# Requests for token rows one tile sooner, and the first weight pair rounded ahead of the first turned rows

**Profile.** How to read it: one execution, slowest core, us unless ns; L and a number is a source line. 1 busy time by engine, 2 the same in 40 slices (tenths; PEclk the granted TensorE clock), 3 DMA queues, 4 the chain that set the end, 5 groups by cost and what they waited for, 6 DMA issues and landing times. The chain is left out here.

```text
span 4121.2 us, 43612 instructions
## 1 busy us (share of the span) xinstructions
PE 3603.9 (87%) x15862; PEld 2455.6 (60%) x15862; DVE 2839.6 (69%) x5099; ACT 849.6 (21%) x1666; POOL 876.7 (21%) x828
## 2 busy tenths in 40 slices
PE   8999998778778777777999998967788999999998
PEld 6778775223223222223677776756657777877876
DVE  7563668788878878866654567666657557757775
ACT  2111122111111111101211235226642212411000
POOL 2010014444434444432000012124420000100000
PEclk9999999999999999999999998988899999999999
DMA  7323238999999999997333322247752233222321
GB/s 286 135 92 108 99 106 334 421 423 423 423 424 423 422 420 405 423 419 289 117 98 98 126 71 87 103 167 295 295 211 72 73 100 102 84 94 94 100 87 69
DMA packets 201793, 888.06 MB, mean 215 GB/s; under 512 B 22078, under 2 KB 27087, under 8 KB 125427
## 3 DMA queue, kind: packets, MB, share of 16 engines
q0 software_dynamic: 91152, 653.49, 39.0%
q1 hardware_dynamic: 105536, 223.50, 16.4%
q10 hardware_dynamic: 4900, 8.42, 0.6%
HBM read 866.40 MB, written 26.81 MB: 217 GB/s over the span
## 5 line engine op out<-in xcount | busy, mean ns | idle before, releaser
L176 PE MATMUL psum<-ring_high,h_features 128*128 128x512 f32 x1128 | 459.2, 407 | 29.7 <-PEq L48 14.4
L130 DVE CAST ring_high<-ring_raw 128x2048 fp32r<-128x2048 f32 (+2 forms) x163 | 187.8, 1152 | 416.4 <-PE psum L178 340.7
L178 PE MATMUL psum<-ring_high,h_features 128*128 128x512 f32 x1128 | 445.5, 395 | 0.0
L177 PE MATMUL psum<-ring_low,h_features 128*128 128x512 f32 x1128 | 445.1, 395 | 0.0
L1769 PE MATMUL psum<-slots_ring,evacuation_tmp 128*128 128x512 f32 x672 | 333.4, 620 | 91.3 <-DVE evacuation_tmp L1863 91.3
L176 PE MATMUL psum<-h_features,ring_high 128*128 128x512 f32 (+3 forms) x888 | 349.0, 393 | 11.2 <-DVE ring_low L132 3.8
L132 DVE TENSOR_TENSOR ring_low<-ring_raw,ring_high 128x2048 fp32r<-128x2048 f32 (+2 forms) x163 | 349.4, 2144 | 12.2
L178 PE MATMUL psum<-h_features,ring_low 128*128 128x512 f32 (+3 forms) x888 | 345.7, 389 | 0.0
L177 PE MATMUL psum<-h_features,ring_high 128*128 128x512 f32 (+3 forms) x888 | 345.6, 389 | 0.0
L1985 ACT ACTIVATE weight<-score 128x1 f32<-128x1 f32 x512 | 103.6, 203 | 1124.7 <-DVE score L1870 1124.5
L1769 PE MATMUL psum<-slots_features,evacuation_tmp 128*128 128x512 f32 x504 | 251.9, 624 | 63.4 <-DVE evacuation_tmp L1863 63.2
(11 more groups left out here) (697 smaller groups left out, 7053.8 us busy)
## 6 DMA issues: line engine op xcount, KB each, us to landing
ring_raw<-in_w_in SPq DMA_DIRECT2D x94, 1024.0 KB, 5.3
ring_raw<-in_w_up_pairs SPq DMA_DIRECT2D x20, 1024.0 KB, 5.1
ada_ring<-in_w_ada POOLq DMA_DIRECT2D x16, 1024.0 KB, 5.6
ring_raw<-in_w_out SPq DMA_DIRECT2D x12, 1024.0 KB, 5.0
moe_results<-rows_out SPq DMA_DIRECT2D x23, 512.0 KB, 2.9
ring_raw<-in_w_down SPq DMA_DIRECT2D x10, 1024.0 KB, 4.8
ada_ring<-in_w_ada SPq DMA_DIRECT2D x8, 1024.0 KB, 10.4
ring_raw<-in_peer_w_q SPq DMA_DIRECT2D x8, 1024.0 KB, 5.2
```

The lines of the kernel that those rows point to most:

```text
L130: nc.vector.tensor_copy(high, whole)
L176: nc.tensor.matmul(out, a[0], b[0], start=start, stop=False)
L177: nc.tensor.matmul(out, a[0], b[1], start=False, stop=False)
L178: return nc.tensor.matmul(out, a[1], b[0], start=False, stop=stop)
```

**Old kernel.**

| | before |
|---|---|
| time of the profiled execution | 4122.9 us |
| its span | 4121.2 us |
| TensorE busy over the span | 3603.9 us (87%) |
| VectorE busy over the span | 2839.6 us (69%) |
| ScalarE busy over the span | 849.6 us (21%) |
| first and last weight pair asked for | 2743.2 and 3022.2 us |
| weight pair: GpSimd's start of the request to landing, least, median, most | 8.6, 11.0, 12.3 us |
| token rows: the same | 7.3, 8.7, 9.5 us |
| TensorE's idle time ahead of the row transposes that ended with the landing of rows | 67.9 us, 12 times |
| ScalarE's waits for turned rows | 84.3 us, 12 times |
| first result tile stored, last | 2786.4 and 3065.3 us |

**Reference program.**

```python
def grouped_moe(x, w_router, router_bias, w_gate, w_up, w_down):
    t = x.reshape(b * s, d)                      # 512 x 1024
    scores = jax.nn.sigmoid(t @ w_router)        # 16 experts
    ...                                          # each token: one group, its top 2 experts
    combine = jnp.sum(one_hot(e_idx, N_EXPERTS) * w_sel[..., None], 1)
    h = silu(einsum('td,edf->tef', t, w_gate)) * einsum('td,edf->tef', t, w_up)   # f = 256
    y = einsum('tef,efd->td', h * combine[..., None], w_down)
```

**Patch.** In GpSimd's loop the rows of tile s + 1 are now asked for behind the pair of tile s, where the rows of tile s were. ScalarE now rounds both pieces of the first pair ahead of the first turned rows, and VectorE takes the same order.

```diff
                 for s in range(2, ROW_TILES):
                     pair(s)
-                    enter(s)
+                    if s == 2:
+                        enter(s)
+                    if s + 1 < ROW_TILES:
+                        enter(s + 1)
                     if s >= 3:
                         single(s - 1)
                 single(ROW_TILES - 1)
...
-                copy_rows(0)
                 cut_piece(0)
                 cut_piece(1)
+                copy_rows(0)
                 copy_rows(1)
...
-                rest_of_rows(0)
                 cut_rest(0)
                 cut_rest(1)
+                rest_of_rows(0)
                 rest_of_rows(1)
```

**Forecast.** The prediction took the transfers to bound each tile next, at 10.3 us instead of 13.1. 20 tiles gave 56 us less and the start 1 us; it forecast 4065 us, 1.4% less, between 4046 and 4090.

**Effect.** New time over old: 0.9845, so faster.

The changed kernel takes 4057.14 us (median of four runs, 4056.3 to 4058.22) against 4122.15 us of the kernel before in the same comparison: 65.0 us less, a ratio of 0.9845 with a 95% interval of 0.9828 to 0.9862.

What follows compares the result with a forecast made beforehand.

Steps and rivals of the forecast that it cites:

- a loop of about 12 us: In the expert tiles: weight pair, row request and landing form a loop of about 12 us; rows are needed one tile later.
- some 9 us of lead: Rows of every tile from the fourth on get some 9 us more lead over a lateness of about 5; the wait should vanish.
- The new floor: Pace of the expert tiles after the change: transfers allow 10.2 us each if queues never idle, TensorE 9.3; 10.3 us taken.
- The two figures of the sum: Gain over the expert tiles: 20 tiles times (13.1 - 10.3) us each.
- the predicted 56: Time falling away over 20 expert tiles, 56 us, all on the path since tiles follow one another and the merge waits.
- The 262.6 us: Stretch from the third tile's transposes at 2773.31 to the last tile's at 3035.9: 20 tiles, 13.1 us each.
- the third tile's own wait of 5.43 us: At the start of the tiles: this wait of 5.43 us stays, as the third tile's row request hardly moves.
- the second part: ScalarE rounds the first pair while the first rows are on their way; about 2 us leaves the start at most, 1 counted.

**Why the prediction was right.**

**The main cause.** Before, a tile's rows were asked for behind the weight pair of their own tile and landed after TensorE wanted them in every second tile. A tile took 13.00 us on average. With the row requests one tile sooner alone the kernel took 4059.61 instead of 4123.71 us and a tile 9.92 us; with both parts it took 4057.14 us. So the row requests give nearly the whole of the gain. The rounding order alone gave 4120.65 us, a ratio of 0.9997 (0.9987 to 1.0008).

**Why every second tile.** The prediction told of a loop of about 12 us of pair, request and landing. That is only the stretch from a pair's request (2810.87) to the transposes that waited (2822.41). The chain of the kernel before goes on from there and closes after two tiles:

```profile
2824.42 1.07 ACT L3523 CAST row_parts<-psum 128x512 fp32r<-128x512 f32 x2 [4.41 <-PE psum L3406]
2830.68 1.92 ACT L3516 CAST third_cut<-raw 128x2048 fp32r<-128x2048 f32 x1 [0.37 <-PE psum L178]
2832.62 2.29 DVE L3566 TENSOR_TENSOR third_cut<-raw,third_cut 128x2048 fp32r<-128x2048 f32 x1
2835.69 2.99 POOL L3335 DMA_INDIRECT raw<-in_moe_pairs,pieces_of  x1 [9.98 <-ACT last_cut L3516]
2838.98 1.00 POOL L3348 DMA_INDIRECT row_room<-moe_tokens,tokens_of  x1 [0.30 <-issue]
2847.40 1.97 PE L3406 MATMUL psum<-ident,row_room 128*128 128x128 f32 x8 [4.78 <-DMA row_room<-moe_tokens,tokens_of]
```

ScalarE keeps a fixed order. It stood 4.41 us for the late rows, and only behind them came the rounding of the pair whose place a later pair needs. That later pair was asked for 15.5 us behind the one before it (2820.19), its rows stood behind it, and they were late again. From one late row request to the next are 24.8 us (2814.15 to 2838.98). The prediction's forecast did not rest on the 12 us: it took the two tiles as a whole.

**The lead was enough, by little.** The prediction set some 9 us of lead against a lateness of about 5 us and expected the wait to vanish. It did: TensorE's idle time that rows ended fell from 67.9 to 11.6 us, all but 0.3 us of it ahead of the first and the third tile. Of the 4 us or so to spare, half went to slower landings: the rows landed 10.9 us (median) behind their request instead of 8.9, and from the sixth tile on TensorE came to them 11.8 to 14.0 us behind it. A kernel without any row transfers from the third tile on took 4052.56 us, and from the third silu on 9.86 us a tile instead of 10.05 with the whole change, so little of the rows' cost remained to be had.

**The new floor was the right one.** The prediction took the pace after from the transfers, not from TensorE's 9.3 us: a DMA share of 0.80 over two tiles of 25.6 us gives 10.2 us each, and it said 10.3. Measured are 10.01 us at a share of 0.99. That the transfers are that floor is borne out by leaving out the single weight piece, about a quarter of each tile's bytes, from the changed kernel: the tiles fell to 9.34 us and the time to 4040.45 us. The wait for that piece went with its bytes, and what each was worth isn't shown apart. The two figures of the sum were each a little small: 21 tiles and not 20, and 2.99 us each and not 2.8, which makes 62.8 us for the predicted 56. (The 262.6 us that the prediction divided by 20 end at the last of a tile's eight transposes instead of at the first, at 3034.30; rightly it is 261.0, which moves the 13.1 us by less than 0.1.)

**A step that missed: the start.** The prediction said that the third tile's own wait of 5.43 us stays, as its request hardly moves, and gave the second part (the first weight pair rounded ahead of the first turned rows) 1 us for a rounding moved out of the start. The rounding itself brought nothing: the first silu (ScalarE does one a tile, right behind the gate products) came 24.68 us behind the first pair's request before and 25.10 us after. But once the first pair was rounded earlier, the third pair and the third rows were asked for earlier, 17.3 instead of 21.7 us behind the first pair's request, and the third tile's wait fell to 2.37 us. The second silu follows the first by 10.77 instead of 14.17 us. The term was thus 3 us and not 1. Of those 3 us little reached the end: from the first pair's request to the last silu it is 246.1 us with both parts and 247.0 us with the row requests alone. Where transfers set the pace, a tile that starts sooner waits longer for its weights; that the early gain was lost in this way is read from these two profiles and was not tried by itself. The 2.5 us between the two medians are within what the runs scatter.

**A price that the prediction left in the average.** In the kernel before, two tiles took 25.6 us, which are 18.6 us at full pace and 7.0 us more, and only 4.61 us of that was the wait of TensorE for the rows. Most of the rest is TensorE's clock. The windows of the kernel before around that wait; the columns are start and end, length, busy time (and instructions) of TensorE, its weight loads, VectorE, ScalarE and GpSimd, then the granted clock, the DMA share and GB/s; the last two lines are from behind a later wait of 5.44 us:

```profile
2812.00:2817.70 5.70, 5.70 (x27) 4.48 (x25) 5.41 (x6) 4.73 (x5) 5.09 (x3) 1.00 0.69 224
2817.80:2822.40 4.60, 0.00 (x1) 0.00 (x0) 4.25 (x3) 2.17 (x2) 2.36 (x2) 0.93 0.97 405
2822.40:2824.40 2.00, 1.99 (x9) 1.99 (x10) 0.00 (x0) 0.00 (x0) 1.70 (x2) 0.50 1.15 389
2824.40:2827.40 3.00, 3.00 (x12) 2.36 (x12) 1.29 (x2) 1.66 (x3) 1.00 (x2) 0.87 0.87 350
...
2901.40:2906.40 5.00, 5.00 (x16) 4.32 (x17) 1.29 (x2) 1.55 (x3) 1.94 (x2) 0.50 0.98 370
2906.40:2907.40 1.00, 1.00 (x4) 0.76 (x4) 0.00 (x0) 0.11 (x1) 0.00 (x0) 0.64 1.11 475
```

TensorE stood still for 4.6 us, and then worked for 2.0 us at a granted clock of 0.50 (1.2 GHz), before it came back to 2.4 GHz. The tile from one silu to the next took 15.5 us (2817.84 to 2833.34): 9.3 us of work, 4.6 us of wait and some 1.6 us more, of which the clock accounts for about 1.4 (2.0 us at half and 3.0 us at 0.87). This was the mildest of ten such tiles. Behind the later wait the clock was 0.50 for 5.0 us, and that tile took 17.7 us (2895.96 to 2913.64), 2.9 us over work and wait. The Trainium skill, "TensorE: Matmul & The Clock Gate", section "Part 1: The HAM clock gate (the "warmup" mystery)", says that the gate gives either half or all of 2.4 GHz, depending on how busy the engine has recently been; the 0.50 here agrees, and a mean of 0.87 over a stretch is then a mixture of the two. From the second silu to the last, the 21 tiles took 77.3 us over 9.32 us each: 53.6 us in ten waits for rows, and 23.7 us more, 2.4 us for each wait. The changed kernel takes 14.5 us over the same floor, 0.7 us a tile, which the transfers take back. The forecast held because it compared whole tiles with whole tiles; a sum of the waits alone would have missed both of these terms.

**What to carry to other kernels.**

Where an engine waits for a small transfer every few tiles, look at the place of its request in its queue: here a transfer of at most 0.5 MB stood behind one of 2 MB that itself had to wait for a buffer, and a request one tile sooner, with no byte and no instruction less, was worth 1.5% (4059.61 instead of 4123.71 us). Price such a change by the next floor of the whole tile, and read that floor from the DMA share as well as from the busy engines: 0.80 of a 12.8 us tile said 10.2 us, and 10.0 us it was. Once the transfer engines are nearly full, an earlier start of one tile need not reach the end (here 3 us at the start left 0.8 us at the last tile), and fewer bytes help: with a quarter of them gone, and the wait for them, the tiles fell to 9.3 us.

**What the runs showed of the hardware.**

A kernel without the row transfers from the third tile on had a DMA share of 0.97 instead of the changed kernel's 0.99 and, from the third silu on, 9.86 instead of 10.05 us a tile. Between 2770 and 2970 us the packets under 512 bytes fell from 3130 to 968, but the bytes only from 75.1 to 73.6 MB, so the rows as such were a cheap load, and nearly all that they cost before was their lateness.

At full transfer engines the landing of a weight pair took 13.2 us (median) instead of 10.9, and that of a result store 8.9 instead of 4.5 us. With 1 MB less per tile, at a share near 0.8, the pairs landed in 11.3 us and the stores in 2.8 us. The landing of the store moved most, by a factor of three, but not with the mean share alone: in the kernel before it took 4.5 us at a mean share of 0.76 over this stretch, where full and idle times alternate.

A part of the rows' lateness before lay in GpSimd's request for the pair ahead of them. In the tile whose rows were asked for at 2814.15 it took 2.98 us, from 2810.87 to 2813.85, where the request for a single piece at 2824.77 took 0.94 us. VectorE and GpSimd at that time and later:

```profile
2810.74 2.29 DVE L3566 TENSOR_TENSOR ring_low<-row_room,ring_high 128x2048 fp32r<-128x2048 f32 x1 [0.31 <-ACT ring_high L3516]
...
2814.85 2.29 DVE L3566 TENSOR_TENSOR third_cut<-raw,third_cut 128x2048 fp32r<-128x2048 f32 x1 [0.29 <-ACT third_cut L3516]
2815.45 2.50 POOL L3342 DMA_INDIRECT row_room<-in_moe_singles,pieces_of  x1 [0.30 <-issue]
...
2824.77 0.94 POOL L3342 DMA_INDIRECT raw<-in_moe_singles,pieces_of  x1 [0.31 <-issue]
```

Both long requests (the pair's at 2810.87 and the one at 2815.45) began while VectorE subtracted a whole weight piece, and both ended 0.8 us behind it; so did those at 2820.19 and 2835.69. The short one began with VectorE idle. With 0.94 us for the pair's request the rows would have been asked for some 2 us sooner, an estimate from these rows; no run tried it.
